# One fused VectorE operation per attention head for score bias, row maximum and sink; q scaled per head as it leaves PSUM

**Profiler page.** How to read it: one execution, slowest core, us unless ns; L and a number is a source line. 1 busy time by engine, 2 the same in 40 slices (tenths; PEclk the granted TensorE clock), 3 DMA queues, 4 the chain that set the end, 5 groups by cost and what they waited for, 6 DMA issues and landing times.

```text
span 602.4 us, 8587 instructions; the slowest of 8 cores (593.4 to 602.4 us)
## 1 busy us (share of the span) xinstructions
PE 569.9 (95%) x2776; PEld 466.9 (77%) x2776; DVE 467.3 (78%) x597; ACT 341.4 (57%) x401; POOL 96.3 (16%) x89
## 2 busy tenths in 40 slices
PE   4989999999898999999999999999969999999995
PEld 2688887888686888888888878887857676888884
DVE  2988999769886666666686786779799987899893
ACT  3655355663734544454454673486579547787771
POOL 2000000753331041400221501041140000000000
PEclk9889999999999999999999999999999989999999
DMA  8953015654204113112136456337499998999970
GB/s 240 314 175 106 1 40 171 73 175 31 75 8 63 36 37 71 35 36 69 33 145 208 115 202 198 116 109 277 118 339 333 345 340 274 335 324 326 344 274 35
DMA packets 22157, 98.56 MB, mean 164 GB/s; under 512 B 2466, under 2 KB 2786, under 8 KB 16354
## 3 DMA queue, kind: packets, MB, share of 16 engines
q1 hardware_dynamic: 19730, 93.79, 46.3%
q10 hardware_dynamic: 2384, 4.23, 5.8%
HBM read 97.45 MB, written 0.56 MB: 163 GB/s over the span
## 4 chain that ended last, share of the span: by engine, by line
PE 72%; DVE 13%; DMA 5%; issue 5%; ACT 3%; DVEq 0%; SPq 0%; ACTq 0%
PE ps L1308 11%; PE ps L1309 10%; PE ps L1310 10%; PE ps L1316 9%; PE ps L1317 8%; PE ps L1319 8%; DMA wraw<-wp 4%; PE ps L1418 3%; DVE cacc L943 2%; DVE llo L1180 2%; PE ps L1565 2%; PE ps L1432 2%; DVE wlo L924 2%; DMA xr<-xt 2%; DVE xr L902 1%
## 5 line engine op out<-in xcount | busy, mean ns | idle before, releaser
L1308 PE MATMUL ps<-h_all,whi 128*128 128x512 f32 (+1 forms) x336 | 134.9, 401 | 1.1 <-DVE craw L953 1.1
L1310 PE MATMUL ps<-h_all,wlo 128*128 128x512 f32 (+1 forms) x336 | 131.4, 391 | 0.0
L1309 PE MATMUL ps<-h_all,whi 128*128 128x512 f32 (+1 forms) x336 | 131.3, 391 | 0.0
L943 DVE SCALAR_TENSOR_TENSOR cacc<-praw,cols_sb,cacc 128x1024 f32<-128x1024 f32 x80 | 107.6, 1345 | 9.8 <-ACT cacc L578 1.5
L1180 DVE TENSOR_TENSOR llo<-lraw,lhi 128x2048 fp32r<-128x2048 f32 x45 | 100.9, 2287 | 8.2 <-ACT lhi L773 8.0
L924 DVE TENSOR_TENSOR wlo<-wraw,whi 128x1024 fp32r<-128x1024 f32 x76 | 97.0, 1312 | 12.6 <-ACT whi L536 12.2
L536 ACT CAST whi<-wraw 128x1024 fp32r<-128x1024 f32 x76 | 78.0, 1047 | 24.9 <-DMA wraw<-wp 23.2
L773 ACT CAST lhi<-lraw 128x2048 fp32r<-128x2048 f32 x45 | 84.1, 1910 | 7.3 <-PE ps L1319 4.7
L1308 PEld LDWEIGHTS ps<-h_all,whi 128*128 128x128 f32 x336 | 64.0, 190 | 15.8 <-issue 3.9
L1310 PEld LDWEIGHTS ps<-h_all,wlo 128*128 128x128 f32 x336 | 63.9, 190 | 13.0
L1309 PEld LDWEIGHTS ps<-h_all,whi 128*128 128x128 f32 x336 | 64.1, 191 | 12.0
(11 more groups left out here) (234 smaller groups left out, 970.5 us busy)
## 6 DMA issues: line engine op xcount, KB each, us to landing
lraw<-wp SPq DMA_DIRECT2D x45, 1024.0 KB, 12.3
wraw<-wp SPq DMA_DIRECT2D x76, 512.0 KB, 5.3
seg<-cum_d ACTq DMA_DIRECT2D x16, 256.0 KB, 5.7
xr<-xt SPq DMA_DIRECT2D x4, 640.0 KB, 14.0
xr<-xt SPq DMA_DIRECT2D x4, 384.0 KB, 6.4
post<-post SPq DMA_DIRECT2D x2, 512.0 KB, 9.2
x_res<-x_own SPq DMA_DIRECT2D x1, 512.0 KB, 13.3
out<-result SPq DMA_DIRECT2D x2, 256.0 KB, 2.1
```

Source lines behind the costliest of these rows:

```text
L943: ins = ve.scalar_tensor_tensor(dst[:], src[:, :, j:j + CHUNK], w(j), dst[:], ALU.mult, ALU.add)
L1308: te.matmul(dst, wh[:, w], cols_(h_hi, k), start=k == 0, stop=False, skip_group_check=True)
L1309: te.matmul(dst, wh[:, w], cols_(h_lo, k), start=False, stop=False, skip_group_check=True)
L1310: ins = te.matmul(dst, wl[:, w], cols_(h_hi, k), start=False, stop=k == KT - 1, skip_group_check=True)
```

**Old kernel.**

| What | us |
|---|---|
| Time, median of 3 runs (603.78 to 605.28) | 604.16 |
| The profiled execution: its time | 603.99 |
| Its span on the slowest core, core 2 (cores: 593.4 to 602.4) | 602.4 |
| TensorE busy in that span | 569.9 (95%) |
| VectorE busy | 467.3 (78%) |
| ScalarE busy | 341.4 (57%) |
| GpSimd busy | 96.3 (16%) |
| TensorE busy in 145 to 165 us (unit 0), of 20 | 16.99 |
| TensorE busy in 165 to 185 us, of 20 | 20.00 |
| TensorE busy in 185 to 205 us (unit 1), of 20 | 18.01 |
| TensorE busy in 205 to 285 us (units 2 and 3), of 80 | 80.00 |
| The one ScalarE copy of q out of PSUM (line 651) | 1.01 |
| ScalarE idle soon after that copy | 3.72 |
| GpSimd idle from 60.7 us, after its `zeros` | 43.76 |

**Task.**

```python
scores = einsum('bnqkrd,bnskd->bnkrqs', qb, kwin) * (Dh ** -0.5)
dist = abs(q_pos[:, :, None] - k_pos[:, None, :])
slopes = exp2(-8.0 * arange(1, H + 1) / H).reshape(KV, R)
bias = -slopes[None, :, :, None, None] * dist[:, None, None]
scores = where(valid, scores + bias, -inf)
m = maximum(max(scores, axis=-1), sink_l)
p = exp(scores - m[..., None])
denom = sum(p, axis=-1) + exp(sink_l - m)
out = einsum('bnkrqs,bnskd->bnqkrd', p, vwin) / denom
```

**Patch.** The bias operation and the pairwise maximum become one operation per head, which adds distances and scores, multiplies by the head's slope, and starts its maximum from the sink: max over the row of slope x (dist + score), and the sink. For that q is divided by the slope and multiplied by 1/8 as ScalarE copies it out of PSUM, now in 8 operations of 128x128 with a scale per lane, where it was one of 128x1024. The scales are written by GpSimd in 16 small fills after `zeros`. The exponential no longer scales. The join of maxima and sink (one operation of 128x4 per unit) is gone; the negation and the sink difference stay.

```diff
--- before.py
+++ after.py
@@ -76,6 +76,11 @@
     return u // 2, 2 * (u // 2) + p % 2, 2 * (u % 2) + p // 2
 
 
+def slope(head):
+
+    return 2.0 ** (-8.0 * (head + 1) / QH)
+
+
 def pair_last(q):
 
     return 5 * (q // 2) + 2 + 2 * (q % 2)
@@ -217,6 +222,7 @@
     z_sb = at("z_sb", [P, INNER], r1 + 8 * K)
     b_tok = at("b_tok", [P, NT, STATE], r1 + 20 * K)
     zeros = at("zeros", [P, 2 * P], r1 + 24 * K, BF16)
+    q_gain = at("q_gain", [P, KT], r1 + 25 * K)
     q_t = at("q_t", [P, KT, CHUNK], r1 + 28 * K)
     k_t = at("k_t", [P, 2, 3 * CHUNK], r1 + 32 * K)
     v_sb = at("v_sb", [P, 3, KVD], r1 + 35 * K)
@@ -474,6 +480,12 @@
 
             pool.wait_ge(S("h_lo_done"), NB * XQ)
             gp.memset(zeros[:], 0.0).then_inc(S("zeros_done"), 1)
+            pool.wait_ge(S("zeros_done"), 1)
+            for t in range(KT):
+                for part in range(2):
+                    head = (2 * (t // QR) + part) * QR + t % QR
+                    gp.memset(q_gain[part * HEAD:(part + 1) * HEAD, t:t + 1], SCALE / slope(head)).then_inc(S("gain_done"), 1)
+                    pool.wait_ge(S("gain_done"), 2 * t + part + 1)
 
             weigh = [0]
 
@@ -648,14 +660,17 @@
 
             def q_turned():
                 act.wait_ge(S("q_turned"), 1)
-                sc.copy(q_t[:].rearrange("p (a t) l -> p a (t l)", a=2), ps[:, 6:8, :]).then_inc(S("q_moved"), 1)
+                act.wait_ge(S("gain_done"), 2 * KT)
+                for t in range(KT):
+                    sc.activation(q_t[:, t, :], ps[:, 6 + t // 4, (t % 4) * P:(t % 4 + 1) * P], ACT.Copy,
+                                  scale=q_gain[:, t:t + 1]).then_inc(S("q_moved"), 1)
 
             def exps(a):
 
                 p = a % 2
                 act.wait_ge(S("max_done"), a + 1)
                 for r in range(QR):
-                    sc.activation(prob[:, r, :], prob[:, r, :], ACT.Exp, bias=soft[:, p, 2, r:r + 1], scale=SCALE,
+                    sc.activation(prob[:, r, :], prob[:, r, :], ACT.Exp, bias=soft[:, p, 2, r:r + 1],
                                   accum_out=soft[:, p, 3, r:r + 1]).then_inc(S("exp_done"), 1)
                 sc.activation(soft[:, p, 5, :], soft[:, p, 5, :], ACT.Exp).then_inc(S("exp_done"), 1)
 
@@ -1073,17 +1088,13 @@
                     dve.wait_ge(S("p_turned"), a * QR)
                 for r in (2 * half, 2 * half + 1):
                     _, kv, j = head_at(a, r)
-                    slope = 2.0 ** (-8.0 * (kv * QR + j + 1) / QH)
                     dve.wait_ge(S("scored"), a * QR + r + 1)
-                    ve.scalar_tensor_tensor(prob[:, r, :], dist[:], slope / SCALE, ps[:, 7 - r % 2, 0:3 * CHUNK], ALU.mult, ALU.add
-                                            ).then_inc(S("biased"), 1)
-                dve.wait_ge(S("biased"), a * QR + 2 * half + 2)
-                hs = slice(2 * half, 2 * half + 2)
-                ve.tensor_reduce(soft[:, p, 0, hs], prob[:, hs, :], AX_X, ALU.max).then_inc(S("max_part"), 1)
+                    sink = ROW_SINK + a * QR + r
+                    ve.tensor_tensor_reduce(prob[:, r, :], dist[:], ps[:, 7 - r % 2, 0:3 * CHUNK], slope(kv * QR + j),
+                                            rows[:, sink:sink + 1], ALU.add, ALU.max, soft[:, p, 1, r:r + 1]).then_inc(S("biased"), 1)
                 if half:
                     sink = rows[:, ROW_SINK + a * QR:ROW_SINK + (a + 1) * QR]
-                    dve.wait_ge(S("max_part"), 2 * (a + 1))
-                    link(ve.scalar_tensor_tensor(soft[:, p, 1, :], soft[:, p, 0, :], SCALE, sink, ALU.mult, ALU.max))
+                    dve.wait_ge(S("biased"), (a + 1) * QR)
                     link(ve.tensor_scalar(soft[:, p, 2, :], soft[:, p, 1, :], -1.0, None, ALU.mult))
                     ve.tensor_tensor(soft[:, p, 5, :], sink, soft[:, p, 1, :], ALU.subtract).then_inc(S("max_done"), 1)
 
@@ -1527,10 +1538,10 @@
                 for t in range(KT):
                     ins = te.transpose(ps[:, 6 + t // 4, (t % 4) * P:(t % 4 + 1) * P], q_tok[:, t * P:(t + 1) * P], ident[:])
                 ins.then_inc(S("q_turned"), 1)
-                held[6] = held[7] = ("q_moved", 1)
+                held[6] = held[7] = ("q_moved", KT)
 
             def score(a, half):
-                pe.wait_ge(S("q_moved"), 1)
+                pe.wait_ge(S("q_moved"), KT)
                 pair = (2 * half, 2 * half + 1)
                 for r in pair:
                     take(7 - r % 2)
@@ -1730,6 +1741,7 @@
                 pe.wait_ge(S("f_lo_done"), m // 2 + 1)
                 late(("ffn_out", m), f_hi, f_lo, [(ps[:, 6 + b, :], two_banks[b]) for b in range(2)], m == 0, m == FT // 2 - 1, 2 * m, 2)
 
+    mybir.codegen_inst_isa_subclasses(nc)
     return nc
```

**Predicted.** The prediction took TensorE, busy 95% of the span, to bound the kernel. Removing its waits in units 0 and 1, up to 5.5 us on core 2 but 2 to 3.2 on core 6, summed to about 3.5 us: 600.7 us, range 598.4 to 603.6.

**Outcome.** The kernel now needs 0.63% less time.

The changed kernel takes 599.99 us (median of 8 runs), the kernel before 603.94 us in its 8 runs beside it. The ratio is 0.9937, 95% interval 0.9912 to 0.9963: faster by 0.63%, or 3.8 us (2.2 to 5.3). One execution of the kernel before and three of the changed one were slow (up to 654.9 us, the cores of one die at a lower granted clock); the ratio compares the others, 601.5 to 605.3 us before and 597.2 to 600.0 us after.

What follows compares the result with a forecast made beforehand.

Steps and rivals of the forecast that it cites:

- the sum: Whole kernel: the forecast's gains and costs together save about 3.5 us.
- the main place: TensorE's stops for the first exponential in units 0 and 1: 3.7 us together on the slowest core, 2.1 on core 6.
- the forecast's own terms: Per core: up to 5.5 us gained on core 2, only 2 to 3.2 us on core 6, which ends near 598.5.
- The fused operation's price: VectorE in attention: 16 fused operations at 0.55 to 0.65 us each, the upper end allowing for an accumulator read.
- the 6 to 7 forecast: VectorE in attention: some 6 to 7 us saved, about 1.7 us per unit.
- The feared half rate: Fused operation at about 1.05 us, no cheaper for VectorE, and the clock falls elsewhere: 604.8 us; slower given 0.07.
- Unit 1, the step that was mis-sized: Unit 1's first exponential: one maximum off the chain, worth 0.9 us, and negation before GpSimd's operation; the 1.91 us wait goes.
- a clock loss of 1.8 us: Behind unit 1's wait, slowest core: about 3.6 us ran at 1.2 GHz instead of 2.4; this 1.8 us loss should vanish.
- Which core sets the end: Core 6, span 601.2 us, gains only 2 to 3.2 us and then sets the end near 598.5 us.
- What was right to leave at nothing: Units 2 and 3, where TensorE never waits: their savings bring nothing.
- the q side: Scaled q copies cost ScalarE 1 to 2 us, fills some on GpSimd; idle time there is 3.7 and 43.8 us.

**Why the prediction was right, and where it missed.**

**The main cause.** The kernel got faster because TensorE no longer stops for the first exponential of unit 0, the first four of attention's 16 heads (on one core of the profiled execution 0.87 us of that wait were left). With one fused operation per head in place of a bias operation per head and a maximum per pair, VectorE reached that exponential's bias 2.09 us sooner (from the first bias operation 6.81 us in place of 8.90), and TensorE had waited 1.8 to 1.9 us there on every core. With only unit 0 in the fused form the kernel took 600.34 us against 603.64, ratio 0.9945 (0.9931 to 0.9958): as much as the whole change at 0.9937 (0.9912 to 0.9963), within the intervals. With only unit 1 fused it was 0.9986, with only units 2 and 3 it was 1.0015, and with the scaled q but no fused operation 1.0021.

**What the forecast said of the sum.** It gave 600.7 us for a change of 3.5 us; measured were 599.99 us, and 3.8 us (2.2 to 5.3). The direction, the main place and the size of the change held. The executions of the changed kernel that the ratio compares took 597.2 to 600.0 us, all below 600.7. The 3.5 us also don't follow from the forecast's own terms: a slowest core that falls from 602.4 to 598.5 us gives 3.9.

**The fused operation's price.** It was taken at 0.55 to 0.65 us. Its records are 0.608 us on the mean, plus 0.083 us for reading the accumulator, and two of them start 0.53 us apart. Attention's biases, maxima and joins with the sink took 16.4 us of VectorE from 140 to 275 us (8.1, 7.6 and 0.7); the fused operations and their reads take 10.4 us (9.1 and 1.3). That is 0.65 us each with the read, and the 6.0 us saved are the lower end of the 6 to 7 forecast. The feared half rate, about 1.05 us, didn't come. The Trainium skill, "VectorE: DVE Perf Modes", section "Two Vector instructions with no wait between them", says that an operation which also writes out its accumulator is two instructions, the main one and a read; the trace agrees, with 16 reads of 83 ns behind 16 fused operations.

**Unit 1, the step that was mis-sized.** The forecast read unit 1 from the slowest core, where TensorE waited 1.91 us and a clock loss of 1.8 us followed, and expected both to be won there. But unit 1's own wait was about 0.26 us on six of the eight cores. On the two others (1.75 and 1.91 us) one short VectorE operation met GpSimd's addition of 128x1024 and lasted 1.66 or 1.82 us in place of 0.16 or 0.17. Fused alone, unit 1 gave 0.14%, or 0.8 us (0.1 to 1.5). That run doesn't price it cleanly, as unit 0's wait was 2.2 to 3.5 us on three of its cores. On top of unit 0, unit 1 took TensorE's idle time from 2.08 to 1.43 us on the mean of the cores, and no gain in time is shown: the ratio was 0.9953 for both and 0.9945 for unit 0 alone. The forecast also had VectorE's negation, which gives the exponential its bias, end before GpSimd's operation begins. On the slowest core after it did, but the next short operations then met GpSimd's. Timeline of the changed kernel, core 1, unit 1:

```profile
183.26 0.16 DVE L1099 TENSOR_TENSOR soft<-rows_sb,soft 128x4 f32<-128x4 f32 x1
...
183.36 2.12 DVE L953 TENSOR_TENSOR praw<-praw,rows_sb 128x14 f32<-128x14 f32 x4
...
183.49 1.90 POOL L445 TENSOR_TENSOR seg<-seg,acum_own 128x1024 f32<-128x1024 f32 x1 [16.91 <-DMA seg<-cum_d]
...
193.72 1.06 PE L1429 MATMUL ps<-ident,cacc 128*128 128x128 f32 x8 [0.93 <-ACT cacc L595]
```

The four small operations at the head of the convolution took 2.12 us in place of the 0.40 us that they take in unit 0, the convolution began 1.7 us later for it, and TensorE waited 0.93 us for it a step on. On this core the collision wasn't removed but moved, and part of what unit 1 won was given back. Cores 0, 2 and 3, where GpSimd's operation overlapped the convolution itself, waited 0.66 to 0.67 us at the same place; on cores 4 to 7 it had ended before the unit's negation, and there was no such wait.

**Which core sets the end.** The forecast had core 6 gain 2 to 3.2 us and set the end near 598.5 us. Core 6 fell from 601.2 to 595.8 us, and cores 0 and 1 ended last, at 598.5. The number agreed by luck, the core didn't. One core's span changes by several us between executions of the same kernel (core 0 of the changed one: 592.3 to 598.5 us in the five that the ratio compares), so a forecast core by core has nothing to hold on to; the mean over cores and runs has.

**What was right to leave at nothing.** Units 2 and 3 brought nothing, and the q side was hidden: ScalarE's eight scaled copies took 2.17 us where the single copy took 1.01, and 2.40 us of idle time were left behind them.

**What the 3.8 us are made of.** TensorE's idle time from 120 to 200 us fell by 2.8 us on the mean of the cores, 1.0 us less than the time did. Before, the granted clock was 0.96 over 40 us of that stretch on three cores, an estimated loss of 1.6 us on each or 0.6 us on the mean of the eight; after, it was 1.00 on all. Together that is 3.4 us, beside the 3.3 us by which the cores' mean span fell (598.5 to 595.2). The last 0.5 us are a slowest core that lies nearer to the mean. With only unit 0 fused it is much the same: of 3.3 us, 2.6 are in the mean span (598.4 to 595.8 over the executions compared), where TensorE's idle time fell by 1.9 us and the mean granted clock rose from 0.9877 to 0.9890, an estimated 0.8 us. No run holds the clock fixed, so its part is worked out and not shown.

**What stays open.** It isn't settled why two of the kernels that gain nothing were 0.15 and 0.2% slower than before, just outside of no difference. In both, unit 0's wait was 2.8 to 3.5 us on several cores in place of 1.8, but TensorE's mean idle time from 120 to 200 us was 4.1 us in one and 3.7 in the other, against 3.9 before.

**What to carry to other kernels.**

Look for the place where the busiest engine stops, and take the work out of the chain in front of that one stop: four units of attention got about the same saving on VectorE, 1.5 us each, and one of them carried nearly the whole gain. Compare that stop on all cores before pricing it: unit 0's 1.8 us was there on eight of eight, unit 1's 1.8 to 1.9 us on two of eight. A wait that comes from two engines meeting isn't safely won by starting sooner: on the slowest core here the collision fell on the next operation.

**What the runs showed of the hardware.**

When one of VectorE's small operations on SBUF starts while GpSimd adds 128x1024 (1.90 us alone), it ends only when GpSimd's operation does. The clearest case, timeline of core 0 of the kernel with only units 2 and 3 fused:

```profile
150.98 1.90 POOL L445 TENSOR_TENSOR seg<-seg,acum_own 128x1024 f32<-128x1024 f32 x1 [10.58 <-DMA seg<-cum_d]
151.00 1.90 DVE L1109 TENSOR_SCALAR soft<-soft 128x4 f32<-128x4 f32 x1
...
155.50 0.52 PE L1576 MATMUL ps<-ident,prob 128*128 128x128 f32 x3 [3.50 <-ACT prob L673]
```

An operation of 4 elements per lane, 0.17 us elsewhere, lasted 1.90 us, and TensorE's wait for unit 0 was 3.50 us in place of 1.8. In the other direction, GpSimd's addition took 2.77 us on core 1 of the changed kernel, where it began at 151.22 us during the convolution. Not every VectorE operation is held: on core 5 of the changed kernel a fused operation, which reads its scores from PSUM, ran at 145.05 us inside GpSimd's addition (144.11 to 146.01) and took its usual 0.60 us. GpSimd's addition waits for a DMA and began anywhere from 144.1 to 151.2 us on the eight cores of that execution, so which operation it meets differs from core to core. The Trainium skill, "GPSIMD Engine Reference", section "Specifications", says that GpSimd's SBUF interfaces are shared with VectorE, with contention where the VectorE instruction has two SBUF inputs or runs in a 2-port mode. The records agree for operations with two SBUF inputs (the join with the sink, 0.16 to 1.66 us; four edge products, 0.40 to 2.12 us); that the one-input negation runs in such a mode is not shown by a record.

The collisions also hide a saving from the busy times. VectorE was busy 467.3 us on the slowest core before and 467.0 after, though 6.0 us of work had gone. The convolution's two lines over the whole execution tell why. Core 1 of the changed kernel, then core 2 of the one before (busy us, mean ns, idle before):

```profile
L958 DVE SCALAR_TENSOR_TENSOR cacc<-praw,cols_sb,cacc 128x1024 f32<-128x1024 f32 x80 | 110.5, 1381 | 9.7 <-ACT cacc L590 1.5
L953 DVE TENSOR_TENSOR praw<-praw,rows_sb 128x14 f32<-128x14 f32 x80 | 14.9, 249 | 1.5 <-ACT praw L579 1.5
```

```profile
L943 DVE SCALAR_TENSOR_TENSOR cacc<-praw,cols_sb,cacc 128x1024 f32<-128x1024 f32 x80 | 107.6, 1345 | 9.8 <-ACT cacc L578 1.5
L938 DVE TENSOR_TENSOR praw<-praw,rows_sb 128x14 f32<-128x14 f32 x80 | 9.9, 186 | 1.5 <-ACT praw L567 1.5
```

The same 160 operations took 7.9 us more. On core 5, where neither kernel's convolution was stretched much (106.1 us both times), VectorE's busy time fell from 463.3 to 456.3 us.
